# VectorE's order inside a slot of the input projections: attention steps ahead of the weight split in layers two and three

**Trace summary.** One profiled execution on the slowest core, in us unless ns is written; L12 is line 12 of the kernel. 1 busy time (PEld: TensorE's weight loads), 2 busy tenths in 40 slices (PEclk: granted clock), 3 DMA queues, 4 the chain that ended last, 5 costly groups with the idle time before them and its releaser, 6 DMA issues.

```text
span 1039.2 us, 21815 instructions
## 1 busy us (share of the span) xinstructions
PE 1025.1 (99%) x7372; PEld 942.4 (91%) x7372; DVE 796.5 (77%) x1301; ACT 635.4 (61%) x1188; POOL 236.8 (23%) x204
## 2 busy tenths in 40 slices
PE   8999999999999999999999999999999999999998
PEld 7989988888889898888888899999898999999988
DVE  6875897877665988988777569978968579999853
ACT  7754775665554667766666456766666666666532
POOL 3200044444110000244443110000201034444300
PEclk9999999999999999999999999999999999999999
DMA  8543465655665332655666654543333355555563
GB/s 299 184 140 94 129 224 192 186 191 179 199 187 184 122 103 71 212 189 184 194 186 186 200 186 155 166 159 123 112 132 122 131 165 193 182 182 182 179 204 104
DMA packets 52483, 174.36 MB, mean 168 GB/s; under 512 B 5952, under 2 KB 7232, under 8 KB 52288
## 3 DMA queue, kind: packets, MB, share of 16 engines
q1 hardware_dynamic: 52416, 173.46, 52.1%
HBM read 172.39 MB, written 1.05 MB: 167 GB/s over the span
## 4 chain that ended last, share of the span: by engine, by line
PE 55%; DVE 5%; ACT 2%; issue 1%; DMA 0%; DVEq 0%; SPq 0%; ACTq 0%
PE bank L773 7%; PE bank L771 6%; PE bank L772 6%; PE scores L773 4%; PE scores L769 4%; PE scores L767 4%; PE bank L767 3%; PE bank L769 3%; PE scores L772 2%; PE scores L771 2%; PE scores L766 2%; PE bank L766 2%; PE bank L799 2%; PE bank L800 2%; PE bank L801 2%; DVE ring_parts L1735 1%
## 5 line engine op out<-in xcount | busy, mean ns | idle before, releaser
L1735 DVE TENSOR_TENSOR ring_parts<-ring_raw,ring_parts 128x1024 fp32r<-128x1024 f32 (+2 forms) x343 | 421.4, 1232 | 34.6 <-ACT ring_parts L1225 28.9
L1225 ACT ACTIVATE ring_parts<-ring_raw 128x1024 fp32r<-128x1024 f32 (+2 forms) x343 | 341.5, 999 | 63.2 <-PE scores L767 28.1
L773 PE MATMUL bank<-xw_parts,ring_parts 128*128 128x256 f32 x648 | 182.2, 281 | 0.0
L771 PE MATMUL bank<-xw_parts,ring_parts 128*128 128x256 f32 x472 | 136.6, 289 | 0.3 <-DVE con L1880 0.2
L772 PE MATMUL bank<-xw_parts,ring_parts 128*128 128x256 f32 x472 | 133.4, 283 | 0.0
L773 PEld LDWEIGHTS bank<-xw_parts,ring_parts 128*128 128x128 f32 x648 | 123.4, 190 | 7.5
L799 PE MATMUL bank<-ring_parts,xw_parts 128*128 128x256 f32 x384 | 112.9, 294 | 0.2 <-DVE u L1923 0.2
L800 PE MATMUL bank<-ring_parts,xw_parts 128*128 128x256 f32 x384 | 108.5, 283 | 0.0
L801 PE MATMUL bank<-ring_parts,xw_parts 128*128 128x256 f32 x384 | 108.4, 282 | 0.0
L773 PE MATMUL bank<-act_parts,ring_parts 128*128 128x256 f32 x381 | 107.8, 283 | 0.0
L1655 POOL TENSOR_TENSOR act_parts<-tmp,act_parts 128x256 f32 (+1 forms) x66 | 61.7, 935 | 166.3 <-ACT act_parts L1301 166.3
(11 more groups left out here) (273 smaller groups left out, 2555.0 us busy)
## 6 DMA issues: line engine op xcount, KB each, us to landing
ring_raw<-w_up SPq DMA_DIRECT2D x132, 512.0 KB, 3.6
ring_raw<-w_in SPq DMA_DIRECT2D x85, 512.0 KB, 3.6
ring_raw<-w_down SPq DMA_DIRECT2D x48, 512.0 KB, 3.5
ring_raw<-w_down SPq DMA_DIRECT2D x24, 384.0 KB, 4.0
ring_raw<-w_oa SPq DMA_DIRECT2D x16, 256.0 KB, 2.6
ring_raw<-w_ob SPq DMA_DIRECT2D x16, 256.0 KB, 2.9
ring_raw<-w_oa SPq DMA_DIRECT2D x8, 512.0 KB, 3.6
ring_raw<-w_ob SPq DMA_DIRECT2D x8, 512.0 KB, 3.6
```

Of the source, the lines that this page charges most:

```text
L771: mm(ps[:, 0:T], w_hi, high(parts, t), start=start, stop=False)
L773: return mm(ps[:, 0:T], w_lo, high(parts, t), start=False, stop=stop)
L1225: A(ring_hi[:, slot * DM:slot * DM + width], ring_raw[:, slot * DM:slot * DM + width], ACT.Copy).then_inc(hi_done, 1)
L1735: V.tensor_tensor(ring_lo[:, a:b], ring_raw[:, a:b], ring_hi[:, a:b].bitcast(f32), SUB).then_inc(lo_done, 1)
```

**Old kernel.**

| | before |
|---|---|
| median time (three runs, 1041.34 to 1041.59) | 1041.55 us |
| profiled execution: its own time | 1041.01 us |
| profiled execution: span of the trace | 1039.2 us |
| TensorE matmul (PE) busy | 1025.1 us, 99% |
| VectorE (DVE) busy | 796.5 us, 77% |
| ScalarE (ACT) busy | 635.4 us, 61% |
| DVE weight split, L1735 | x343, mean 1232 ns |
| idle of DVE in 330 to 440 us until exp (ACT L1436) of the attention ended | 7.1 us in 6 waits |
| idle of DVE in 620 to 850 us until exp (ACT L1523) ended | 8.8 us in 7 waits |
| idle of DVE in 620 to 850 us until a split's high part (ACT L1225) ended | 3.6 us in 7 waits |
| idle of ACT in 620 to 850 us until the maxima (DVE L2144) ended | 20.2 us in 8 waits |

**Task.**

```python
# layer 0: retention + memory attention; layer 1: differential attention + memory attention
h = rms_norm(x, attn_norm_w[layer]);  u = h @ w_in[layer]          # 1024 x 2560, 20 tiles of 128 columns
# layer 1: q, k are normed per head, scores + bias, two softmax maps, a = p0 - lam * p1, o = a @ v
x = x + concat([o_main, o_mem]) @ w_out[layer]
x = x + (silu(gate) * up) @ w_down[layer]
# layer 2 (third): proj = rms_norm(x) @ w_in_2                      # 45 tiles of 128 columns
#   Mamba-2 SSD mixer (conv, decay, gates) + forgetting attention with normed q, k over 16 heads
x = x + concat([y_ssd, y_fox]) @ w_out_2
x = x + (silu(conv gate) * conv value) @ w_down_2
```

**Patch.** In the projections `in1` and `in2` VectorE takes the LATE steps of a slot before the split, right after the MIDDLE steps. In `in0` and in the output projections nothing changes. No instruction is added or removed; TensorE, ScalarE, GpSimd and the DMA queue keep their order.

```diff
-            def run(name, evac, after=None, q=None, unrolled=False, before=None, before_split=None, last_turns=0, splits={}):
+            def run(name, evac, after=None, q=None, unrolled=False, before=None, before_split=None, last_turns=0, splits={}, steps_first=False):
...
                     if before_split:
                         before_split(ph, i, c)
+                    if after and steps_first:
+                        after(ph, i, c)
                     if not early:
                         for b in splits.get(c, (c,)):
                             for j, d in split_steps(ph, i, b):
                                 split_lo(ph, j, d)
-                    if after:
+                    if after and not steps_first:
                         after(ph, i, c)
...
                 run(f"in{layer}", in_evac(layer), follow(layer, 0, LATE), q, before=follow(layer, 0, EARLY),
-                    before_split=middle)
+                    before_split=middle, steps_first=layer > 0)
```

**Effect.** New time over old: 1.0025, so close to no change.

The changed kernel takes 1043.88 us (median of 9 runs, 1042.45 to 1045.0) against 1041.29 us for the kernel before (9 runs, 1040.71 to 1041.59). The ratio is 1.0025, with a 95% interval of 1.0016 to 1.0033: the change costs 2.6 us. The profiled execution itself took 1045.0 us, with a span of 1043.2 us; it lies at the upper end of the runs.

What follows compares the result with a forecast made beforehand. TensorE was taken to bound both projections. A gain of 0.6 to 1.5 us over three gaps, less 0.5 us of new waits, gave about 0.5 us: predicted 1041.0 us, range 1038.9 to 1043.2 us.

Steps and rivals of the forecast that it cites:

- TensorE bounds both projections: Both projections: TensorE is busy without a gap in most ten-microsecond stretches; its three largest losses are 4.8 us together.
- low parts made three tiles ahead: Weight splits: low parts come later, but about two tiles of TensorE's work ahead, so few waits on them are expected.
- steps that stand ready behind the split: VectorE's late steps: a step ready behind the split starts up to 1.22 us sooner; one awaiting another engine gains less.
- 0.6 to 1.5 us of gain: TensorE's three largest gaps: 0.2 to 0.5 us gained at each.
- 0.2 us for the forgetting attention: First forgetting pair: maxima start 0.18 us after the last score product, so could come only 0.2 us earlier.
- the head sums were to start 0.5 us sooner: Second layer: head sums gain some 0.5 us, exponentials and squares follow, and TensorE's 1.54 us gap shrinks by about 0.5 us.
- 0.5 us for new waits: VectorE, idle where the split covered ScalarE's 0.63 us of squares and its own hand-over: 0.5 us taken off the gain.
- The other side that was named: VectorE idles, evacuations come late, TensorE stops in some eight slots by 0.3 us: 1044.0 us; slower by over 0.2%: 0.21.

**Why the prediction was wrong.**

It forecast 1041.0 us, 0.5 us faster than the kernel before, with a range up to 1043.2 us. The time was 1043.88 us, 2.6 us slower: the wrong side, and out of the range.

**The main cause.** The split of 1.2 us had covered VectorE's waits for ScalarE in the norms of queries and keys. These norms have two late steps on VectorE: the head sums, which wait for ScalarE's squares, and the root steps, which wait for its roots. With the two steps ahead of the split VectorE stood idle 9.2 us ahead of the root steps (2.0 before) and 5.2 us ahead of the head sums (0.3 before), and the split came only then, directly ahead of the next tile's evacuation and early steps. With those two steps put back behind the split and everything else left ahead of it the kernel took 1037.89 us, 6.0 us less than the changed one and 3.4 us less than the one before. With those two alone ahead it took 1053.96 us. TensorE felt it at two stops: ahead of a norm of the second layer 1.98 us instead of 1.54, and ahead of the last SSD output of the third layer 1.89 us instead of 0.77, with the clock at half speed behind both in the profiled execution.

**Right: TensorE bounds both projections and loses its time in a few stops.** The whole difference of the profiled execution, but for 0.4 us at its start, lies in the attention stretches of the second (+2.7 us) and the third layer (+1.0 us).

**Right: low parts made three tiles ahead don't come too late.** In the changed kernel TensorE waited 0.3 us, once, for a split of L1735.

**Right in kind, too small: steps that stand ready behind the split gain when they go ahead of it.** The prediction took 0.6 to 1.5 us of gain, and allowed 0.2 us for the forgetting attention because its first pair of heads had its maxima only 0.18 us behind its scores. The stop of 1.5 us was at a later pair, whose maxima stood ready behind the split. TensorE's waits of 2.3 us ahead of the transposes of the forgetting attention are gone in the changed kernel. With all late steps but the norm's ahead the gain was 3.4 us: the maxima ahead of that stop came 1.1 us sooner, the stop went from 1.50 to 0.37 us, and the stop of 1.54 us in the second layer was gone. In the changed kernel all this was given back.

**The step that failed: the head sums were to start 0.5 us sooner, and ScalarE's later squares with them, so that TensorE's stop of 1.54 us would shrink by 0.5 us.** That sum read one slot by itself, from its evacuation on. The order is a cycle, though: a split that leaves its place ahead of the late steps lands behind them, and so ahead of the next slot's evacuation. In the slot before, VectorE waited 1.30 us for ScalarE's roots instead of 0.17 us and then made its split of 1.22 us; the evacuation came 1.4 us later, the head sums and ScalarE's later squares 1.0 us later and not 0.5 us sooner, and TensorE's stop grew to 1.98 us. The Trainium skill says in "PSUM — Partial Sum Buffer", section "Engine vs sequencer instructions", that VectorE's queue is a strict FIFO. The trace agrees: the split, which did not need the roots, stood behind the root steps through their 1.30 us of idle time.

**Mis-sized: 0.5 us for new waits.** It measured 6.0 us, the difference between the norm's two steps behind the split and the other late steps (1037.89 us) and ahead of the split (1043.88 us). VectorE's new idle time in front of them is (9.2 - 2.0) + (5.2 - 0.3) = 12.1 us, so not all of it cost time. With the root steps alone put back behind the split the kernel took 1039.14 us, with the head sums alone put back 1041.50 us. So the head sums ahead cost 1.3 us by themselves and the root steps ahead 3.6 us; the remaining 1.1 us of the 6.0 belong to neither alone, and their cause is open.

**Left out: the clock.** Behind the stops of 1.98 and 1.89 us the granted clock of the profiled execution fell from 1.00 to 0.50 (2.4 to 1.2 GHz), for about 3.4 us each. That takes 1.7 us of full-speed work away each time; the time grew by less. With the order changed in the second layer alone the profiled execution had the same stop of 1.98 us and the full clock behind it, and its second-layer attention took 113.7 us against 114.8 us, 1.1 us less. Of that kernel's ten runs the four with a mean clock of 1.000 took 1042.33 to 1043.06 us, and five with 0.998 took 1043.67 to 1044.58 us. With ten useless matmuls ahead of each of the changed kernel's two stops both stretches were gone in the profile and the median fell from 1043.88 to 1042.38 us. So the clock makes some 1.5 us of the measured 2.6 us. The other 1.1 us are the longer stops themselves, net of what the scores gained, with a little that the useless matmuls cost. The Trainium skill, "TensorE: Matmul & The Clock Gate", section "Terms", puts the penalty at about the time under throttle times (1 - K/N), with K/N 4/8 at half rate: for 3.4 us an estimate of 1.7 us. The rows agree for the work that was lost (0.34 + 0.50 + 0.50 + 0.36 us); of the time, 1.1 us was measured for the stretch in the second layer.

**The other side that was named.** Idle time before the norm's steps and late evacuations were named, with 1044.0 us, close to what was measured. But they were to stop TensorE for a free bank or a low part, in some eight slots; the trace shows instead two longer stops, for squares and for SSD weights, and the clock behind them. That the figure came out is luck.

**What to carry to other kernels.**

In this kernel a filler step that needs nothing soon (a weight split) was worth most right ahead of a step that waits for another engine, and least between a long wait and the evacuation of the next tile. Sort the steps of an in-order engine by what they wait for, not by kind: those that were ready or released by TensorE (scores, gates) gained ahead of the filler, 3.4 us, and those that wait for a round trip through ScalarE lost, 6.0 us. Read a change of order as a change of the whole cycle, and see what the moved step lands in front of. Where a change can make a stop of TensorE longer, count in the clock behind it: here stops of 1.9 and 2.0 us cost 1 to 1.5 us each besides, in the executions in which the clock fell.

**What the runs showed of the hardware that was not expected.**

The clock fell behind stops of 1.98 and 1.89 us of a TensorE that was busy otherwise, for about 3.4 us each; behind the stop of 1.54 us of the kernel before it stayed at 1.00. It doesn't fall each time. With the order changed in the second layer alone it stayed at 1.00 behind an equal stop of 1.98 us, and with only the head sums put back behind the split it stayed at 1.00 behind a stop of 1.90 us at the place where it had fallen behind 1.89 us. The profile of the kernel before has a stretch of low clock too, between 10 and 20 us (mean 0.83), which the changed kernel's has not; the second layer was reached after 327.4 and 327.8 us, so it saved nothing to be without it there. The changed kernel's runs spread over 2.6 us (1042.45 to 1045.0), those of the kernel before over 0.9 us (1040.71 to 1041.59).

In the changed kernel a split took 1.75 us where GpSimd's L1697 ran with it (from 748.06 us, for 0.73 us), and the next split took 1.21 us without it. In the kernel before, the SSD weights stood in that place and took 1.50 us, against 0.94 us in the changed kernel, where GpSimd was idle: the pair took 2.7 us in either order.
